# FFN 1 of a two-block model: two weight tiles multiplied whole, 24 modulation units moved beside FFN 2, output columns split by latents and context

### What does this kernel compute?

```python
ml = (silu(c) @ ada_w + ada_b)       # 9 rows of 1024, for the latents
mc = (silu(c_ctx) @ ada_w + ada_b)   # the same for the context
x = x + 0.5 * ml[2] * swiglu(rms(x, g) * (1 + ml[1]) + ml[0], w_in, w_out)
h = h + 0.5 * mc[2] * swiglu(rms(h, g) * (1 + mc[1]) + mc[0], w_in, w_out)
...
def swiglu(xm, w_in, w_out):         # w_in 1024 x 5632, w_out 2816 x 1024
    a, u = split(xm @ w_in, 2)
    return (silu(a) * u) @ w_out
```

### What does the change do?

The first two input tiles are no longer made by seven products: their four blocks A0, A1 (gate) and U0, U1 (value) are multiplied whole, 96 matmuls in place of 84, and in the first tile TensorE goes step by step (k = 0 to 7) as each 128 rows of the normed input are written. The input is normed for latents and context in turn at each k, and its high and low parts are written per k and half; the forms with sums are made after that, beside the second tile. The 24 units of the second block move to FFN 2, with a buffer of their own for the row (CB2), and the 28 that stay in FFN 1 are laid out anew. The rows of the first block's gain of the output (h1l, h1c) are made in four parts. The output tiles take 512 latent and 256 context columns instead of 384 and 384.

```diff
     MV = [("adat", u, 2 if u < 20 else 1) for u in range(8, 36)]
+    MV_1 = len(MV)
     MV += [("adat2", u, 1) for u in range(24)]
-    MV_CTX, MV_2 = 11, 28
     cbL, cbA = [sig(f"cb{i}", 16) for i in range(2)], sig("cb_act")
...
+                v = CB2 if name == "adat2" else CB[c]
...
+    def dve_mv_second(e, w):
+        w.wait_ge(*mvV.at(len(MV) - 1, 1, 0))
+        e.tensor_tensor(mod2, mod2, vec("ada2_b"), ALU.add).then_inc(*setup.of("mod2"))
+        w.wait_ge(*setup.at("mod2"))
         amp(e, w, "b1a", vec("g_n1"), m2(1), b1a)
         amp(e, w, "b2a", vec("g_n2"), m2(4), b2a)
-        half(e, w, "h2l", m1(8), h2l)
+
+    def dve_second_rows(e, w, F, i):
+        for c in F.more.get("rows2", {}).get(i, ()):
+            dve_mv(e, w, c)
+            if c == len(MV) - 1:
+                dve_mv_second(e, w)
...
+            for c in F.more.get("rows2", {}).get(i, ()):
+                load(e, w, (MV[c][0], MV[c][1], 2048), (mvV, c, 1, 0))
...
-             into=[(0, 0, HALF, xv[:, :, 0:HALF], h1l, "first"), (1, 0, TL - HALF, xv[:, :, HALF:TL], h1l, 0),
-                   (1, TL - HALF, TC, xcv, h1c, 1)],
-             emptied=("first", 1),
+             into=[(0, 0, TL, xv, h1l, 0), (1, 0, TC, xcv, h1c, 1)], emptied=(0, 1),
...
+    WHOLE1 = 2
 
     def order1(j):
 
-        return ("P1", "P2", "P5", "P6", "P7", "P3", "P4") if j else ("P1", "P2", "P5", "P7", "P3", "P6", "P4")
+        if j < WHOLE1:
+            return ("A0", "U0", "A1", "U1")
+        return ("P1", "P2", "P5", "P6", "P7", "P3", "P4")
...
+        if n_ == 0:
+            UNITS1.append(1 if (kind_, q_) in (("in", 3), ("out", 0), ("out", 1), ("out", 2)) else 0)
+        elif n_ < 3:
+            UNITS1.append(1 if kind_ == "out" else 0)
         else:
-            UNITS1.append(1 if kind_ == "in" or q_ < 2 else 0)
+            UNITS1.append(1 if n_ < LAST1 else 0)
     FIRST1 = [sum(UNITS1[:i]) for i in range(len(UNITS1))]
-    assert sum(UNITS1) == len(MV) and max(GR1) == 4
+    assert sum(UNITS1) == MV_1 and max(GR1) == 4
...
+    x_seq = [(part, k) for k in range(KT) for part in x_parts]
+
+    def normed(z, k, h):
+
+        if h and k < 4:
+            return f1_hid[z][:, 2 + k // 2, HALF * (k % 2):HALF * (k % 2) + HALF]
+        P = "P3" if h else ("P1", "P2")[k // 4]
+        return rows(form((FXH, FXL)[z], P), 4)[:, k % 4, :]
...
+        high(0, "A0", "U0")
+        for k in range(KT):
+            full(2 * k)
+            full(2 * k + 1)
+            for h, name in ((0, "first"), (1, "c")):
+                w.wait_ge(*f1A.at("filled", name, k))
+                e.activation(normed(0, k, h), stage(k, h), ACT.Copy).then_inc(*f1A.of("normed high", k, h))
+            if k == 1:
+                high(0, "A1", "U1")
+            if k == 6:
+                high(1, "A0", "U0")
+        high(1, "A1", "U1")
+        for P in ("P5", "P7", "P6", "P4"):
+            w.wait_ge(*f1V.at("form sum", P))
+            act_form(e, w, P, P)
+            if P == "P5":
+                high(2, "P1", "P2")
+            if P == "P7":
+                high(2, "P5")
...
+        def normed_low(k):
+            for h in range(2):
+                w.wait_ge(*f1A.at("normed high", k, h))
+                e.tensor_tensor(normed(1, k, h), stage(k, h), normed(0, k, h).bitcast(F32),
+                                ALU.subtract).then_inc(*f1V.of("normed low", k, h))
...
+        for k in range(KT):
+            scaled(2 * k)
+            scaled(2 * k + 1)
+            if k == 0:
+                weights(0, "A0", "U0")
+            else:
+                normed_low(k - 1)
+            if k == 2:
+                weights(0, "A1", "U1")
+        normed_low(KT - 1)
+        weights(1, "A0", "U0", "A1", "U1")
         diff("P5", "P7", "P5")
-        scaled(14)
-        scaled(15)
-        dve_sum1(e, w, 0, "P7")
-        dve_sum1(e, w, 0, "P6")
-        w.wait_ge(*f1A.at("filled", "c", 7))
         diff("P7", "P6", "P7")
-        weights("P5")
-        low("P3", "P6")
-        dve_sum1(e, w, 0, "P3")
         w.wait_ge(*f1V.at("form sum", "P5"))
-        w.wait_ge(*f1V.at("form low", "P3"))
         diff("P6", "P6", "P5")
+        low("P5")
+        weights(2, "P1", "P2")
         w.wait_ge(*f1V.at("form sum", "P6"))
-        low("P5", "P5")
-        weights("P7")
-        w.wait_ge(*f1V.at("form low", "P2"))
         diff("P4", "P6", "P4")
-        low("P7", "P7")
-        weights("P3")
-        weights("P6")
+        dve_sum1(e, w, 2, "P5")
+        dve_sum1(e, w, 2, "P6")
+        weights(2, "P5")
+        low("P7")
         w.wait_ge(*f1V.at("form sum", "P4"))
-        low("P6", "P6")
-        weights("P4")
-        low("P4", "P4")
-
+        low("P6")
+        low("P4")
...
+        def whole(j):
+
+            b = {}
+            for y in range(2):
+                for h in range(2):
+                    b[y, h] = banks.take(w, "f1", j, y, h)[:, 0:HALF]
+
+            def step(y, h, k):
+                x = ("in", j, ("A0", "A1", "U0", "U1")[2 * y + k // 4])
+                w.wait_ge(*f1V.at("weight low", x))
+                if j == 0:
+                    w.wait_ge(*f1V.at("normed low", k, h))
+                wh, wl = rows(OPH[place(x)], 4)[:, k % 4, :], rows(OPL[place(x)], 4)[:, k % 4, :]
+                mm(e, b[y, h], wh, normed(0, k, h), k == 0, False)
+                mm(e, b[y, h], wh, normed(1, k, h), False, False)
+                m = mm(e, b[y, h], wl, normed(0, k, h), False, k == KT - 1)
+                if k == KT - 1:
+                    m.then_inc(*f1P.of(j, y, h))
+                elif k == 3 and h:
+                    m.then_inc(*f1P.of(j, "AU"[y] + "0"))
+
+            if j == 0:
+                for k in range(KT):
+                    for h in range(2):
+                        for y in range(2):
+                            step(y, h, k)
+            else:
+                for ks in (range(4), range(4, KT)):
+                    for y in range(2):
+                        for h in range(2):
+                            for k in ks:
+                                step(y, h, k)
+            for h in range(2):
+                banks.give(("f1", j, 0, h), (siluA, "f1", j, h))
+                banks.give(("f1", j, 1, h), (gateV, "f1", j, h))
...
-                c, t = slice(128 * y, 128 * y + 128), slice(HALF * x, HALF * x + HALF)
-                b = banks("f1", n, "dn", 2 * q + y, x)[:, 0:HALF]
-                w.wait_ge(*hidP.at("f1", sum(GR1[:n]) + k, x))
+                c, t = slice(128 * y, 128 * y + 128), (slice(0, TL), slice(TL, TL + TC))[x]
+                b = banks("f1", n, "dn", 2 * q + y, x)[:, 0:(TL, TC)[x]]
+                w.wait_ge(*hidP.at("f1", sum(GR1[:n]) + k, 0))
+                w.wait_ge(*hidP.at("f1", sum(GR1[:n]) + k, 1))
...
+    PER2 = {5: 2, 6: 1, 9: 2, 10: 2, 11: 2, 12: 2, 14: 2, 15: 1, 19: 1, 20: 2, 21: 2, 22: 2, 23: 2, 24: 1}
+    ROWS2, c = {}, MV_1
+    for i, n in PER2.items():
+        ROWS2[i] = range(c, c + n)
+        c += n
+    assert c == len(MV)
```

More of the change, by code:

```diff
@@ L574, in build @@
     NIL = al("nil", 512)
+    CB2 = al("cb", 1024)
     tab5 = nc.dram_tensor("s5_tables", (4, 128, 4736), F32, kind="Internal").ap()
@@ L898, in dve_mv @@
         ap, there = weight((name, u, 2048))
-        w.wait_ge(*cbA.at("c2" if n >= MV_2 else "c"))
+        w.wait_ge(*cbA.at("c2" if n >= MV_1 else "c"))
         w.wait_ge(*there)
@@ L905, in dve_mv @@
                 dst = modv[:, f, c:c + 1] if name == "adat" else mod2[:, f:f + 1]
-                v = CB[1] if name == "adat2" else CB[c]
+                v = CB2 if name == "adat2" else CB[c]
                 if c + 1 < nv and n + j:
@@ L910, in dve_mv, with dve_mv_first @@
                                        op1=ALU.mult, accum_out=dst).then_inc(*mvV.of(n, j, c))
[L912 to L919, removed]
+    def dve_mv_first(e, w, c):
+        f = slice(16 + 2 * c, 18 + 2 * c)
+        m = slice(2 * c, 2 * c + 2)
+        w.wait_ge(*mvV.at(c, 1, 1))
+        e.tensor_tensor(modv[:, f, :], modv[:, f, :], vec("ada_b")[:, f].unsqueeze(2).to_broadcast([128, 2, 2]),
+                        ALU.add).then_inc(*setup.of("mod_1", c))
+        w.wait_ge(*setup.at("mod_1", c))
+        e.tensor_scalar(h1l[:, m], modv[:, f, 0], 0.5, None, ALU.mult).then_inc(*setup.of("h1l", c))
+        e.tensor_scalar(h1c[:, m], modv[:, f, 1], 0.5, None, ALU.mult).then_inc(*setup.of("h1c", c))
     def dve_mv_end(e, w):
-        w.wait_ge(*mvV.at(len(MV) - 1, 1, 0))
+        w.wait_ge(*mvV.at(MV_1 - 1, 1, 0))
         e.tensor_tensor(modv[:, 24:72, 0], modv[:, 24:72, 0], vec("ada_b")[:, 24:72], ALU.add).then_inc(*setup.of("mod_l"))
         e.tensor_tensor(modv[:, 24:40, 1], modv[:, 24:40, 1], vec("ada_b")[:, 24:40], ALU.add).then_inc(*setup.of("mod_c"))
-        e.tensor_tensor(mod2, mod2, vec("ada2_b"), ALU.add).then_inc(*setup.of("mod2"))
-        w.wait_ge(*setup.at("mod2"))
+        w.wait_ge(*setup.at("mod_c"))
         amp(e, w, "aml", vec("g_mix"), m1(4), aml)
@@ L929, in dve_mv_end @@
```

(107 more changed lines are left out.)

### Where does the old version spend its time?

The page is one execution under the profiler, slowest core; times in us unless marked ns, Lnnn a source line. Parts: engine busy times, 40 slices in busy tenths (PEclk is TensorE's granted clock), DMA queues, the critical chain, the costliest instruction groups (busy, mean ns, idle before and its releaser), DMA issues.

```text
span 2754.6 us, 33388 instructions
## 1 busy us (share of the span) xinstructions
PE 2566.0 (93%) x13308; PEld 2180.1 (79%) x13308; DVE 1758.4 (64%) x2844; ACT 1084.0 (39%) x1673; POOL 497.5 (18%) x476
## 2 busy tenths in 40 slices
PE   6899999997999998999999999999979788999998
PEld 3799999896989996976788777888858565788886
DVE  4989898897888888537742356555464665543444
ACT  4422322325566554214432233232333336443343
POOL 0000100101765654000000001010010441020111
PEclk8899999998999999999999999999989889999999
DMA  6144355453111102220032223233313522222221
GB/s 262 70 157 149 144 193 199 161 205 141 62 69 66 66 31 96 77 92 1 31 122 92 92 96 137 104 124 134 122 72 96 149 59 84 107 92 105 102 86 44
DMA packets 59562, 295.65 MB, mean 107 GB/s; under 512 B 14864, under 2 KB 20112, under 8 KB 31376
## 3 DMA queue, kind: packets, MB, share of 16 engines
q1 hardware_dynamic: 58256, 283.57, 28.5%
q10 hardware_dynamic: 1152, 9.96, 0.9%
HBM read 271.75 MB, written 20.71 MB: 106 GB/s over the span
## 4 chain that ended last, share of the span: by engine, by line
PE 68%; DVE 18%; ACT 5%; issue 4%; POOL 3%; DMA 2%; SPq 0%; DVEq 0%; another core or an unknown queue 0%; ACTq 0%; POOLq 0%
PE ps L314 67%; DVE w L909 2%; DVE ol L1308 1%; DVE cst L1548 1%; DMA w<-in_adat 1%; DVE of L1327 1%; POOL rp L3456 1%; DVE junk L909 1%; POOL h L1635 1%; DVE spare L1308 1%; DVE yt L1592 1%; POOL x L1896 1%; DVE sparef L1327 1%; POOL x L1895 1%; DVE x L1620 0%
## 5 line engine op out<-in xcount | busy, mean ns | idle before, releaser
L314 PE MATMUL ps<-xs,wh 128*128 128x512 f32 x1408 | 438.6, 393 | 8.8 <-DVE xs L995 7.8
L314 PEld LDWEIGHTS ps<-xs,wh 128*128 128x128 f32 x1408 | 266.3, 190 | 66.7 <-issue 10.2
L314 PE MATMUL ps<-xs,wl 128*128 128x512 f32 x704 | 275.8, 392 | 0.0
L945 DVE TENSOR_TENSOR wl<-w,wh 128x2048 fp32r<-128x2048 f32 (+2 forms) x76 | 167.8, 2209 | 166.3 <-ACT wh L939 166.2
L314 PE MATMUL ps<-x1h,wl 128*128 128x512 f32 x584 | 232.1, 397 | 0.0
L314 PE MATMUL ps<-x1h,wh 128*128 128x512 f32 x528 | 213.5, 404 | 5.9 <-DVE x1lr L1748 3.7
L314 PE MATMUL ps<-h,wh 128*128 128x512 f32 x704 | 216.7, 389 | 0.0
L314 PE MATMUL ps<-x1lr,wh 128*128 128x512 f32 x528 | 209.2, 396 | 0.0
L939 ACT ACTIVATE wh<-w 128x2048 fp32r<-128x2048 f32 (+2 forms) x76 | 140.4, 1849 | 165.6 <-PE ps L314 141.1
L314 PE MATMUL ps<-fh,oh 128*128 128x384 f32 x440 | 153.6, 349 | 34.4 <-DVE fl L1415 20.9
L961 DVE TENSOR_TENSOR wl<-w,wh 128x2048 fp32r<-128x2048 f32 x46 | 109.5, 2381 | 100.2 <-ACT wh L952 100.1
(11 more groups left out here) (566 smaller groups left out, 6157.9 us busy)
## 6 DMA issues: line engine op xcount, KB each, us to landing
w<-in_adat SPq DMA_DIRECT2D x52, 1024.0 KB, 5.6
w<-in_f1i SPq DMA_DIRECT2D x22, 1024.0 KB, 6.6
w<-in_f2i SPq DMA_DIRECT2D x22, 1024.0 KB, 4.7
w<-in_f3i SPq DMA_DIRECT2D x22, 1024.0 KB, 4.8
w<-in_f1o SPq DMA_DIRECT2D x20, 512.0 KB, 4.8
s_tables<-t ACTq DMA_DIRECT2D x4, 2368.0 KB, 7.4
w<-in_ada SPq DMA_DIRECT2D x8, 1024.0 KB, 9.5
w<-in_whf SPq DMA_DIRECT2D x8, 1024.0 KB, 4.8
```

The costliest lines, as they stand in the source:

```text
L314: return e.matmul(out, l, r, start=st, stop=sp)
L945: e.tensor_tensor(lo[:, 0:key[2]], ap, hi[:, 0:key[2]].bitcast(F32), ALU.subtract).then_inc(*loV.of(key))
```

### How fast was the old version?

| | before |
|---|---|
| median of 3 runs | 2761.16 us (2758.08 to 2762.07) |
| profiled execution | 2756.44 us, span 2754.6 us |
| PE busy | 2566.0 us (93%), 13308 matmuls |
| VectorE (DVE) busy | 1758.4 us (64%) |
| ScalarE (ACT) busy | 1084.0 us (39%) |
| GpSimd (POOL) busy | 497.5 us (18%) |
| chain that ended last | PE 68%, DVE 18%, ACT 5%, issue 4% |

### What was predicted before the run?

The prediction took FFN 1 to be bound by VectorE more than by TensorE. FFN 1 gains about 36 us and FFN 2 costs 4 us, so 32 us less: 2729 us, range 2710 to 2748 us.

### Did it help?

Faster: a run takes 1.7% less time than it did.

The changed kernel takes 2713.39 us (median of 6 runs, 2710.98 to 2715.50) beside 2761.61 us for the kernel before (6 runs, 2756.38 to 2763.09). The ratio is 0.9829, 95% interval 0.9817 to 0.9842: 48 us less. The profiled execution of the changed kernel took 2715.5 us with a span of 2713.6 us. It is the longest of its six, and that of before (2756.44 us) lies at the lower end of the range of that kernel, so the two traces differ by only 41.0 us.

What follows compares the result with a forecast made beforehand.

Steps and rivals of the forecast that it cites:

- the gain of FFN 1: FFN 1: its end moves from about 625 to 588 us, a gain of about 36 us in all.
- the price in FFN 2: FFN 2: most of the 58 us of moved VectorE work hides; 4 us charged for waits at tiles with two units.
- The sum of 568 us: FFN 1: with TensorE the limit, the other 20 tiles and outputs, 2736 matmuls or 476 us, end at 568 us.
- the 20 us of waits: FFN 1: waits that stay, 13.5 us before the first passes of the output tiles and perhaps 7 elsewhere.
- The start: FFN 1: fed per step, TensorE begins near 52 us, ends the first tile near 75, the second near 92.
- The output columns: Output tiles of FFN 1: the new column split should give or cost 2 us at most.
- The strongest counter-case of the forecast: New units delay FFN 2's weight splits, about 30 us in all; FFN 1's start gains nothing; 2768 us, no own chance given.

### Why was the prediction right, and where its terms were off?

The forecast was 2729 us with a range of 2710 to 2748 us, and faster by over 0.2% with chance 0.91. The kernel takes 2713.39 us, ratio 0.9829 (0.9817 to 0.9842). The direction and the mechanism were right, and the gain was half as large again as forecast (48 us for 32). Two terms were too small, with opposite signs: the gain of FFN 1 (36 us forecast, 64.7 us in the traces) and the price in FFN 2 (4 us forecast, 19.7 us). That they hid a part of each other was luck: with the forecast price of FFN 2 the kernel would have come to about 2698 us (2713.4 less 15.7), below the range.

**The main cause: FFN 1 was held by VectorE, and it no longer is.** In the traces the stage fell from 600.5 to 535.8 us, 64.7 us less. The unchanged kernel had VectorE busy for 535.2 of those 600.5 us. The changed one has 465.7 us of it, and from 126 to 550 us the chain of waits holds only matmuls: 2436 in 423.46 us. TensorE's idle time in the stage fell from 67.8 to 19.1 us, and its busy time by 16.1 us in spite of 24 more matmuls, with a mean granted clock of 0.98 instead of 0.95.

The 64.7 us have three parts. A unit is a 128x2048 weight tile that VectorE multiplies by a row and sums. Moving the second block's 24 units alone took 30.0 us from the stage. The first two tiles made whole, with the output columns, and all units still in FFN 1, took 19.7 us. The two together took 49.2 us where the 28 units that stay were placed otherwise, so these parts simply add. The last 15.5 us are the place of those 28: with six of the twelve two-row units beside input tiles instead of one and nothing but the layout touched, the stage grew from 535.8 to 551.3 us and the kernel from 2713.4 to 2725.5 us, with VectorE's busy time unchanged. A unit that computes two rows makes an input tile 17.2 us of VectorE's chain, and TensorE needs 14.6 us for it; TensorE pays for this when the group ends (35 matmuls between 210 and 220 us, where the changed kernel makes 59). The change has eleven of these twelve units beside output tiles. The forecast has no term for the place of the units. How much the place would give without the whole first tiles was not tried.

**The forecast for the gain of FFN 1, 36 us, was 28 us too small.** It went by the end of TensorE's work, near 625 us before and 588 us after. In the traces the last matmul of FFN 1 ends at 632.8 us before and at 568.1 us after. So the end before was read 8 us too early, and the end after was put 20 us too late. The sum of 568 us that the forecast made for TensorE alone came true. What did not come are the 20 us of waits that it added to it: 13.5 us before the output tiles, as before, and 7 us elsewhere. TensorE's waits in the stage (engine, line, waited for: us in total, times, longest), in the kernel before:

```profile
PE ps L314 <- DVE fl L1415: 20.9, 3, 9.7
PE ps L314 <- DVE ol L1308: 18.8, 9, 4.0
PE ps L314 <- POOL h L1635: 10.0, 6, 2.4
PE ps L314 <- DVE q L723: 8.3, 1, 8.3
PE ps L314 <- DVE spare L1308: 7.0, 4, 2.7
```

and in the changed kernel:

```profile
PE ps L314 <- DVE q L724: 10.3, 1, 10.3
PE ps L314 <- DVE fl L1434: 4.6, 1, 4.6
PE ps L314 <- POOL h L1664: 1.4, 1, 1.4
PE ps L314 <- ACT yt L1504: 0.8, 1, 0.8
```

The waits for q stand behind the last matmul of FFN 1 and the 4.6 us ahead of the first, so 2.2 us are left of the waits in between. The wait named after GpSimd was charged as if it were independent of VectorE. It went from 10.0 to 1.4 us, with GpSimd as busy as before (45.7 and 46.7 us). Part of that comes from less work on VectorE (6.7 us with the units moved alone) and part from the place of the units (6.5 us with the whole change but six two-row units beside input tiles).

**The start was sized well.** Fed step by step, TensorE was to begin near 52 us and be through the second tile near 92 us. It began at 54.6 us, and went on to seven-product tiles at 90.45 us. It was granted the full clock between 60 and 80 us, where the kernel before was granted 0.59. The start was not run without the new output columns.

**The output columns gave nothing,** as the forecast of 2 us at most had it: with 384 and 384 columns put back the kernel took 2713.03 us.

**The price in FFN 2 was forecast at 4 us and was 19.7 us.** The argument was that VectorE had half of its time free there. Its added work, 56.6 us, did fit in total. But it stands in program order ahead of the split of the next weight tile, and each unit also waits for its own weights. The chain of the changed kernel in FFN 2 shows the loop (pieces under 0.1 us are left out):

```profile
1831.33 2.21 DVE wl L958
1833.56 0.33 SPq L684
1833.93 6.75 DMA w<-in_adat
1840.70 2.38 DVE w L910 x4
1843.08 2.21 DVE wl L958
1845.32 0.33 SPq L684
1845.69 14.03 DMA w<-in_adat
```

VectorE ends a weight split (wl), and that frees one of the four weight buffers; only then is the next unit's load issued; it lands 7 us later; VectorE works off the unit and only then makes the next split. A round takes about 12 us, longer than the 11 us (48 matmuls of 230 ns) that TensorE needs for a tile. The last load of these lines takes 14.03 us; a table transfer of 2368 KB was issued 0.3 us after it. Waits of the changed kernel from 1561 to 1973 us, of VectorE:

```profile
DVE w L910 <- DMA w<-in_adat: 23.2, 7, 5.8
```

and of TensorE:

```profile
PE ps L314 <- DVE wl L958: 13.0, 7, 7.9
```

In the kernel before, TensorE's wait for this split is 1.0 us. The longest wait, 7.86 us, ends at 1864.38 us, and after it the granted clock is half:

```profile
1858.00:1862.00 4.00, 0.00 (x0) 0.00 (x0) 2.26 (x3) 0.00 (x0) 0.00 (x0) 0.77 0.92 385
1862.00:1866.00 4.00, 1.62 (x4) 1.33 (x5) 3.96 (x9) 1.05 (x2) 0.34 (x1) 0.50 0.25 50
1866.00:1870.00 4.00, 4.00 (x11) 3.13 (x10) 3.87 (x14) 1.39 (x1) 1.00 (x1) 0.50 0.96 403
```

In the last of these windows TensorE is busy throughout and starts 11 matmuls at a clock of 0.50, which is 1.2 GHz. The Trainium skill (TensorE: Matmul & The Clock Gate, section "HAM oscillation — how this bites in real kernels") says that a long enough wait for data between bursts of matmuls sets TensorE back to half clock, so that the next burst starts slow; this trace agrees. The 19.7 us have two parts: TensorE is idle for 12.1 us more in the stage, and busy for 7.6 us more with the same 1692 matmuls, at a mean granted clock of 0.97 instead of 0.99.

Two experiments take the loop apart, each in one execution. With the 24 loads left out and VectorE's operations whole, FFN 2 lost 7.5 us; with the loads and each operation cut to 64 of its 1024 columns it lost 3.0 us; with both it loses 19.7 us, and 18.0 us in two other runs with the same FFN 2. So 7 to 9 us belong to neither alone: a late split makes a late load, and a late load makes a late split. The strongest counter-case of the forecast put 30 us on FFN 2 and nothing on the start. Two thirds of its price came true; it failed at the start and at the limit of FFN 1.

### What carries over to other kernels?

Work moved to a stage with free time on its engine is free only if it neither waits for anything nor stands ahead of what the limiting engine waits for; free time in percent does not tell that; the order of the instructions and the number of buffers that they share do. Size a stage by its tiles, not by its total: with VectorE's busy time the same, units beside the tiles that have time for them were worth 12 us of the kernel. And when one engine holds up a stage, the small waits named after other engines in it can be its own: here those named after GpSimd went from 10.0 to 1.4 us with GpSimd as busy as before. Such waits can't be added to a forecast as they stand.

### What did the runs show of the hardware?

TensorE can run a long stretch of FFN 1 without a gap at 174 ns for each pass, each with a weight load of its own: 2436 in 423.46 us. The passes have 384 columns, in the output tiles 512 and 256 by turns. After a wait of 7.86 us TensorE ran at a granted clock of 0.50 (1.2 GHz), 11 passes of 512 columns in 4 us, where at full clock in the kernel before it starts 454 in 100 us. The 1024 KB loads of the units took 5.3 us from issue to landing at the median in FFN 2, and one of them 14.0 us, with a 2368 KB table transfer issued 0.3 us after it. No run left that transfer out, so it is the likely cause and not a shown one.
